# Loading the recurrence's first two weight tiles, and splitting the first, inside the attention stage's programs

## What was changed

The recurrence's Split is made before the attention, by a class of its own, on semaphores of its own that are cleared at the end of the layer. Its buffers have fixed addresses, which are those of the attention's weight buffers: the two raw ones lie over the attention's raw buffers 0 and 1, the parts, now interleaved high and low, over its raw buffers 2 and 3 and its parts. SyncE in the attention issues the loads of ("K", 0) and ("R", 0) once the attention's last tile in the same raw buffer is split. In the last head ScalarE makes the high part of ("K", 0), behind its two copies of the turned attention, and VectorE the low part, ahead of the last normalization. The same three instructions (two loads, and the split in two halves) are gone from the beginning of the recurrence.

```diff
@@ attention_stage, SyncE @@
             for n in range(len(items)):
                 split.load(sp, n)
 
+            for n in range(following.R):
+                sp.wait_ge(split.lo_out, last_use(n) + 1)
+                following.load(sp, n)
@@ attention_stage, ScalarE, in the loop over the heads @@
                     a.copy(attnT[:, r * HALF:(r + 1) * HALF], PS[:, 3 + r, :]).then_inc(turned_out, 1)
                 if ahead("Q", h + 2):
                     split.hi(act, ahead("Q", h + 2))
+                if h == DA_HEADS - 1:
+                    act.wait_ge(split.lo_out, len(items))
+                    following.hi(act, 0)
                 act.wait_ge(out_mm, h + 1)
@@ attention_stage, VectorE, in the loop over the heads @@
                 if ahead("Q", h + 2):
                     split.lo(dve, ahead("Q", h + 2))
+                if h == DA_HEADS - 1:
+                    following.lo(dve, 0)
                 dve.wait_ge(out_rstd, h + 1)
@@ new class @@
+class RecurrenceInputs:
+    def __init__(self, nc, sem, d):
...
+        self.split = split = Split(nc, sem, items, 2, 3)
+        self.place = nc.sbuf_base
+        raw = nc.alloc_sbuf_tensor_at("recurrence_raw", [P, split.R, D], F32, offset=self.place)
+        parts = nc.alloc_sbuf_tensor_at("recurrence_parts", [P, split.N, 2, D], F32R, offset=self.place + 4 * split.R * D)
+        split.raw = [raw[:, j, :] for j in range(split.R)]
+        split.high, split.low = ([parts[:, j, w, :] for j in range(split.N)] for w in range(2))
+
+    def take_place(self, ctx):
+        space = self.split.R + 2 * self.split.N
+        assert self.nc.sbuf_base == self.place
+        ctx.enter_context(self.nc.sbuf_tensor("recurrence_space", [P, space, D], F32))
@@ recurrence_stage @@
-        split = Split(nc, sem, items, 2, 3)
-        split.take_raw(ctx)
-        split.take_parts(ctx)
+        inputs.take_place(ctx)
@@ recurrence_stage, SyncE @@
-            for n in range(at["R", 5] + 1):
+            for n in range(split.R, at["R", 5] + 1):
                 split.load(sp, n)
@@ recurrence_stage, ScalarE @@
             chain.link(a.activation(m.attn_out[:, :, :], m.attn_out[:, :, :], ACT.Copy, scale=m.col("subln")))
-            split.hi(act, at["K", 0])
             decay_and_rate(0, 0)
@@ recurrence_stage, VectorE @@
-            split.lo(dve, at["K", 0])
             dve.wait_ge(preset, 2)
@@ layer @@
+            inputs = RecurrenceInputs(nc, semaphores(nc, ctx, "m_"), d)
+            attention_stage(nc, m, d, lora, inputs.split)
+            recurrence_stage(nc, m, d, lora, late, inputs)
```

More of the change, by code:

```diff
@@ L255, in product, with attention_stage @@
     return mm(out, left[1], right[0], start=False, stop=stop)
-def attention_stage(nc, m, d, lora):
+def attention_stage(nc, m, d, lora, following):
     PS, cols, keep, xh, xl = m.PS, m.cols, m.keep, m.xh, m.xl
@@ L297, in attention_stage, with last_use @@
         split.take_parts(ctx)
+        def last_use(slot):
+            return max(n for n in range(len(items)) if n % split.R == slot)
         vtok = sb("v_tokens", [P, NT, D])
@@ L648, in _, with item_of @@
                 v.tensor_scalar(onorm[:, :], PS[:, 2, P:2 * P], rstd, None, ALU.mult).then_inc(out_normed, 1)
-def recurrence_stage(nc, m, d, lora, late):
-    PS, xh, xl, cols, own_r, own_v = m.PS, m.xh, m.xl, m.cols, m.own_r, m.own_v
-    G = NT // 2
-    SLOTS = 9
-    QUARTER = S // 4
-    Y = m.mix_out
-    INST, NB = NT, CHUNK // BLOCK
-    with ExitStack() as ctx:
-        def sb(name, shape):
-            return ctx.enter_context(nc.sbuf_tensor(name, shape, F32))
-        sem = semaphores(nc, ctx, "r_")
+class RecurrenceInputs:
+    def __init__(self, nc, sem, d):
+        self.nc = nc
         w_in = tile_rows(d["w_in"][0])
         items, at = [], {}
-        def item(key, c0):
-            at[key] = len(items)
+        def item_of(kind, i):
+            at[kind, i] = len(items)
+            c0 = RW0 + "RKV".index(kind) * D + i * P
             items.append((w_in[:, :, c0:c0 + P], (KT, P), None))
-        def item_of(kind, i):
-            item((kind, i), RW0 + "RKV".index(kind) * D + i * P)
         for kind, i in (("K", 0), ("R", 0), ("R", 1), ("R", 2), ("R", 3), ("V", 0), ("R", 4), ("R", 5), ("R", 6),
@@ L695, in recurrence_stage, with sb @@
             items.append((src[:, k:k + 1, c0:c0 + D], (1, D), None))
+        self.at, self.last = at, LATE
+        self.split = split = Split(nc, sem, items, 2, 3)
[8 more added lines that the diff above has]
+        ctx.enter_context(self.nc.sbuf_tensor("recurrence_space", [P, space, D], F32))
+def recurrence_stage(nc, m, d, lora, late, inputs):
+    PS, xh, xl, cols, own_r, own_v = m.PS, m.xh, m.xl, m.cols, m.own_r, m.own_v
+    G = NT // 2
+    SLOTS = 9
+    QUARTER = S // 4
+    Y = m.mix_out
+    INST, NB = NT, CHUNK // BLOCK
+    with ExitStack() as ctx:
+        def sb(name, shape):
+            return ctx.enter_context(nc.sbuf_tensor(name, shape, F32))
+        sem = semaphores(nc, ctx, "r_")
+        split, at, LATE = inputs.split, inputs.at, inputs.last
         LATE_SLOT = [t + t // KT for t in range(len(LATE))]
         AFTER_LAST = 2
-        split = Split(nc, sem, items, 2, 3)
-        split.take_raw(ctx)
-        split.take_parts(ctx)
+        inputs.take_place(ctx)
         sig = sb("sigmoid_decay", [P, S])
@@ L2408, in layer @@
         with nc.sbuf_tensor("lora", [P, S], F32) as lora:
-            attention_stage(nc, m, d, lora)
-            recurrence_stage(nc, m, d, lora, late)
+            inputs = RecurrenceInputs(nc, semaphores(nc, ctx, "m_"), d)
+            attention_stage(nc, m, d, lora, inputs.split)
+            recurrence_stage(nc, m, d, lora, late, inputs)
             own_stage(nc, m, d, stored, sem, late, lora)
```

## The computation

```python
proj = x @ w_in[l]
da_q, da_k, da_v, rw_cols, gate_cols = _split_cols(proj, IN_SPLITS)
...
o = _diff_attention(da_q, da_k, da_v, lam, bias_table)       # 8 heads
o = _rms_norm(o, da_subln_g[l]) * (1.0 - lam_init)
y_da = o.reshape(B, S, DA_V) @ w_da_proj[l]
...
rw_cols = rw_cols + shift_mu[l] * (_token_shift(rw_cols) - rw_cols)
rw_r, rw_k, rw_v, rw_wd, rw_ad, rw_gd = _split_cols(rw_cols, ...)
w_log = -jax.nn.softplus(-(rw_w0[l] + jnp.tanh(rw_wd) @ rw_w2[l])) - 0.5
decay = jnp.exp(-jnp.exp(w_log))
a_ic = jax.nn.sigmoid(rw_a0[l] + rw_ad @ rw_a2[l])
...
y = _rwkv7_recurrence(r_h, heads(decay), k_h, v_h, -kk, kk * a_h)   # 16 heads of 64
...
mixed = jax.nn.sigmoid(gate_a) * y_da + jax.nn.sigmoid(gate_b) * y_rw
x = _layer_norm(DN_ALPHA * x + mixed @ w_mix_out[l], ln1_g[l], ln1_b[l])
```

## The kernel as it stood

| | before |
|---|---|
| time, median of 3 runs | 1191.92 us (1190.73 to 1192.58) |
| the profiled execution's own time | 1183.16 us |
| its span, slowest core (core 5) | 1181.4 us |
| spans of the 8 cores | 1167.1 to 1181.4 us |
| mean granted clock of the 8 cores | 0.946 to 0.959 |
| PE busy | 1041.1 us (88%) |
| PEld busy | 789.2 us (67%) |
| DVE busy | 611.6 us (52%) |
| ACT busy | 505.7 us (43%) |
| HBM read | 114.61 MB |

### Profiler output for the unedited kernel

One profiled execution on the slowest core, in us unless ns is written; L12 is line 12 of the kernel. 1 busy time (PEld: TensorE's weight loads), 2 busy tenths in 40 slices (PEclk: granted clock), 3 DMA queues, 4 the chain that ended last, 5 costly groups with the idle time before them and its releaser, 6 DMA issues. The chain is left out here.

```text
span 1181.4 us, 29758 instructions; the slowest of 8 cores (1167.1 to 1181.4 us)
## 1 busy us (share of the span) xinstructions
PE 1041.1 (88%) x11208; PEld 789.2 (67%) x11208; DVE 611.6 (52%) x977; ACT 505.7 (43%) x780; POOL 259.5 (22%) x689
## 2 busy tenths in 40 slices
PE   5999999998698999999999999997775889869995
PEld 4877778787486666666666666665554567657774
DVE  2212455554272545545454545455544467558886
ACT  3211143433544434443434443433443455547774
POOL 1000000000025454544435544443410100000000
PEclk9999999999799899989899999988888799999998
DMA  8611321200343222212112122224556566739992
GB/s 194 167 36 37 76 71 37 72 19 1 74 123 70 42 41 43 40 36 42 35 23 43 38 41 38 41 39 140 146 159 195 200 207 227 262 123 283 308 326 81
DMA packets 147785, 123.34 MB, mean 104 GB/s; under 512 B 71216, under 2 KB 120128, under 8 KB 147648
## 3 DMA queue, kind: packets, MB, share of 16 engines
q1 hardware_dynamic: 142656, 104.22, 31.9%
q10 hardware_dynamic: 2880, 10.49, 3.0%
q0 software_dynamic: 2112, 6.75, 2.4%
HBM read 114.61 MB, written 6.83 MB: 103 GB/s over the span
## 5 line engine op out<-in xcount | busy, mean ns | idle before, releaser
L253 PE MATMUL PS<-x_high,high 128*128 128x512 f32 (+2 forms) x544 | 220.8, 406 | 5.3 <-DVE low L240 5.2
L254 PE MATMUL PS<-x_low,high 128*128 128x512 f32 (+2 forms) x544 | 201.0, 369 | 0.0
L255 PE MATMUL PS<-x_high,low 128*128 128x512 f32 (+2 forms) x544 | 200.7, 369 | 0.0
L240 DVE TENSOR_TENSOR low<-raw,high 128x1024 fp32r<-128x1024 f32 x75 | 92.0, 1227 | 160.5 <-ACT high L234 160.4
L253 PEld LDWEIGHTS PS<-x_high,high 128*128 128x128 f32 x544 | 104.5, 192 | 33.3 <-issue 11.2
L240 DVE TENSOR_TENSOR low<-late_raw,high 128x1024 fp32r<-128x1024 f32 (+1 forms) x91 | 107.7, 1195 | 34.5 <-ACT high L234 31.5
L234 ACT CAST high<-raw 128x1024 fp32r<-128x1024 f32 x75 | 78.9, 1053 | 108.6 <-PE PS L255 51.5
L1856 POOL TENSOR_TENSOR substitution_term<-blocks_inverted,blocks 64x15 f32<-64x15 f32 (+7 forms) x240 | 86.3, 360 | 164.5 <-DMA blocks<-maps_out 132.1
L255 PEld LDWEIGHTS PS<-x_high,low 128*128 128x128 f32 x544 | 105.1, 193 | 17.9
L234 ACT CAST high<-late_raw 128x1024 fp32r<-128x1024 f32 (+1 forms) x91 | 93.3, 1032 | 47.7 <-PE PS L255 47.3
L254 PEld LDWEIGHTS PS<-x_low,high 128*128 128x128 f32 x544 | 105.4, 194 | 10.3 <-issue 0.5
(11 more groups left out here) (290 smaller groups left out, 1930.2 us busy)
## 6 DMA issues: line engine op xcount, KB each, us to landing
raw<-in_w_in SPq DMA_DIRECT2D x55, 512.0 KB, 4.6
late_raw<-in_w_ffn_in SPq DMA_DIRECT2D x31, 512.0 KB, 8.3
late_raw<-in_w_ffn_out SPq DMA_DIRECT2D x16, 512.0 KB, 9.6
late_raw<-in_w_ckv SPq DMA_DIRECT2D x14, 512.0 KB, 7.9
raw<-in_w_in ACTq DMA_DIRECT2D x12, 512.0 KB, 4.2
more_raw<-in_w_ffn_in SPq DMA_DIRECT2D x9, 512.0 KB, 6.4
raw<-in_xT SPq DMA_DIRECT2D x8, 512.0 KB, 8.7
maps_out<-update_maps SPq DMA_DIRECT2D x32, 128.0 KB, 2.6
```

The source lines that it names most:

```text
L240: self.nc.vector.tensor_tensor(low, self.view(self.raw, n % self.R, shape), high, ALU.subtract).then_inc(self.lo_out, 1)
L253: mm(out, left[0], right[0], start=start, stop=False)
L254: mm(out, left[0], right[1], start=False, stop=False)
L255: return mm(out, left[1], right[0], start=False, stop=stop)
```

## Measured

New time over old: 0.9951, so close to no change.

| | before | after |
|---|---|---|
| time, median of 6 runs each | 1192.18 us (1190.73 to 1193.13) | 1185.70 us (1185.24 to 1189.02) |
| ratio, with its 95% interval | | 0.9951 [0.9938, 0.9964] |
| time of the profiled execution | 1183.16 us | 1185.55 us |
| its span, slowest core | 1181.4 us (core 5) | 1183.6 us (core 1) |
| spans of the 8 cores | 1167.1 to 1181.4 us | 1169.1 to 1183.6 us |

The change gains 0.49%, or 5.8 us of 1192.18 by the ratio (4.3 to 7.4 by its interval); the two medians differ by 6.5 us. The two profiled executions stand the other way round, 1183.16 against 1185.55 us.

The account below looks back on a forecast made before the run. TensorE was taken as the bound around the stage boundary, waiting there for the first key tile. Wait -4.5, clock -0.5 and clearing +0.5 gave about -4.5 us: 1187.4 us, range 1185.0 to 1190.2.

Parts of the forecast that it names:

- The cause: Behind the barrier TensorE stands still 4.51 us for the first key tile's low part; this goes in full, on every core.
- this lead: In the attention, the load is issued when the last tiles are split, some 10 us ahead of need.
- the attention keeps its length: In the attention's tail, the high copy (1.05 us) and low part (1.23 us) fit into idle time, adding no length.
- The clock: Behind the barrier, without the hole, the clock rises somewhat sooner, worth 0 to 1 us; 0.5 taken.
- The added clearing: At the end of the layer, one more semaphore clearing with a barrier costs 0.5 us.
- The sum: Over the whole kernel, -4.5 - 0.5 + 0.5, about -4.5 us, giving 1187.4 us.
- Given back later?: Behind the first keys, everything hangs on them or on the two raw buffers' ring; little is given back.
- The slower-side story: Late split in the attention's last head delays squares and tanh some 3 us, lower clock later; about 1195 us, slower 0.04.

## Afterwards

### Why the prediction was right

**The cause.** The time fell because TensorE no longer stands idle for the first key tile of the recurrence, behind the barrier that ends the attention. On the median core the first key product starts 2.05 us after the beginning of the recurrence instead of 6.76, so 4.71 us are gained; I had forecast 4.51 from one core's row. With only the new places and semaphores, and load and split back in the recurrence, the kernel took 1.0004 [0.9963, 1.0046] of the time before, and the product started at 6.64 us: the layout does not shorten the wait. With the loads early and the split late it started at 4.15 us. So the early load gives 2.6 us (the DMA's part of the wait), the early split 2.1 us. The Trainium skill, "DMA: Bandwidth & Descriptors", section "Rules for kernel authors", says to issue a DMA early and wait on its semaphore late; the trace agrees: the high copy's wait of 2.63 us for its DMA is gone once the load is issued some 20 us ahead. On core 1 the issue of the two loads starts 23.3 us before the copy at 294.26:

```profile
270.97 3.90 SPq L227 DMA_DIRECT2D recurrence_raw<-in_w_in  x2
```

The prediction had put this lead at 10 us; the miss cost nothing, as either is more than the transfer takes (3.9 to 4.0 us from issue to landing on this core).

**What was added to the attention fits into idle time.** That step, by which the attention keeps its length, was right. ScalarE had 1.94 us idle where the 1.07 us copy went, and has 1.00 us left; VectorE's low part ended at 296.66 us, 0.9 us before the normalization. From the squares to the first small matmul it is 5.86 us, before 5.87.

**The clock.** Here the direction was right and the term was too small: forecast 0.5 us, measured 0.94. The second pair of small matmuls, which ends the first key half, starts 14.93 - 9.28 = 5.65 us earlier, and 5.65 - 4.71 = 0.94. The stretch at granted clock 0.5 (1.2 GHz) around the barrier shrank from 13.7 to 6.8 us on every core. That saves so little because much of the old stretch was the hole itself: of the 24 matmuls of the first key half 5.4 us ran at half clock before and 3.4 us after (medians of the eight cores), and half of these 2.0 us is 1.0. When the hole was kept and filled with ten full-size matmuls whose output is thrown away, half clock also lasted 6.8 us and the second pair started 2.55 us earlier with the weights no sooner. So at this place the hole costs its length and clock as well, and the two overlap: 2.55 us by clock alone, 4.71 by the wait, 5.65 together. The time of that kernel did not fall with it (1.0018 [1.0001, 1.0036] of the kernel before), and why is open; so the price of the clock is shown at the boundary and not in the time of the slowest core. The Trainium skill, "TensorE: Matmul & The Clock Gate", section "Part 1: The HAM clock gate (the 'warmup' mystery)", says that the clock gate follows how busy the PE has been recently; the full-size matmuls agree. With small matmuls on 64 rows in the hole instead, PE was busy through it, and half clock lasted 13.7 us as before; there the clock did not follow busy time as the profile counts it, and the measurement decides. The two fillings differ in rows, number format and count, so which of these matters is not shown.

**The added clearing.** Forecast 0.5 us, with no row behind it; measured 0.7. From the first issue of the output's store to the end of the span it is 1181.4 - 1177.18 = 4.22 us before and 1183.6 - 1178.83 = 4.77 after, so 0.55 us; and the time stands 1.94 us over the slowest span on average instead of 1.77, so 0.2 us more. The kernel with places and semaphores alone shows the same two numbers (4.80 and 1.97 us). Timeline of the kernel after, core 1, with the store that is meant:

```profile
1178.83 1.00 SPq L2050 DMA_DIRECT2D out_tokens<-x_tokens  x2
```

**The sum.** 5.6 - 0.7 = 4.9 us less, against 4.5 forecast (1187.4 us) and an interval of 4.3 to 7.4 measured, with the median at 1185.70 us. Forecast and sum lie inside; the run of the whole change on another chip gave 0.9965 [0.9931, 0.9999], or 4.2 us. The medians' 6.5 us are 1.6 more than the sum, and no step of the trace stands for that difference. The forecast's own 4.5 us came so near in part by luck: the wait, the clock and the clearing were each put too low, by 0.2, 0.4 and 0.2 us, and the last of these works against the other two.

**Given back later?** Little, as forecast, in the recurrence: it is 615.4 us long against 622.9 and, in a second trace of before, 621.4. The slower-side story, a late split that delays the tanh and a lower clock later on, did not come: the attention's tail is unchanged, and the lower clock in the last stage comes without the change too, as follows.

**Why the two profiled executions mislead.** The kernel after was traced at 1183.6 us and the kernel before at 1181.4, with a third stage of 262.2 against 254.3 us on the median core. Windows over the third stage, before (core 5):

```profile
927.80:1181.40 253.60, 216.61 (x973) 167.62 (x971) 179.62 (x184) 151.68 (x182) 4.57 (x8) 0.96 0.72 235
```

and after (core 1), with one short window of it:

```profile
920.40:1183.60 263.20, 227.21 (x973) 178.71 (x971) 180.09 (x184) 151.81 (x182) 4.64 (x9) 0.90 0.69 226
```

```profile
1082.00:1084.00 2.00, 2.00 (x9) 1.64 (x9) 1.48 (x2) 1.12 (x2) 0.00 (x0) 0.81 1.00 332
```

The same 973 matmuls take 10.6 us more at a mean clock of 0.90. The clock records of the trace after have 61 to 82 us at 0.81 on each core, those of before none. That the longer third stage is not the change's doing, three runs show. The kernel before with ten full-size matmuls added had 30 to 45 us of the level on all eight cores and a third stage of 256.0 to 260.2 us. The kernel with the layout alone had 262.5 to 264.2 us on four cores and 255.1 to 257.3 on the other four in one execution. And the whole change, run again, had 256.0 to 258.4 us on six of eight cores. That the change makes the level neither more nor less frequent, these single traces can't show.

### What to carry to other kernels

At the boundary of two stages look for the first operand that the second stage can't have before the barrier, and let the first stage fetch and prepare it in buffers that are already dead; the price is a place in the idle time of the engines that prepare it, which the timeline shows. Nearly half of the wait needs the preparation too, not the load alone. Judge a change of half a per cent by timed runs and by the distance between two instructions of one trace, never by the spans of two profiled executions. And a local gain is not yet a gain of the slowest core: the 2.55 us that the ten full-size matmuls won at the boundary did not show in the time.

### What the runs showed of the hardware that I had not expected

- The half-clock stretch around the barrier had one of three lengths: 13.7 us with the first key product at 6.6 to 6.8 us on the median core (and with small matmuls in the hole), 10.2 us with it at 4.15, and 6.8 us with it at 2.05 or with full-size matmuls in the hole; the length was the same on all eight cores of each trace.
- Four small matmuls on 64 rows at half clock, 7.03 us in their row and back to back with the pair ahead of them, kept PE at 100% and the clock at half. With ten full-size ones, 3.68 us, behind the pair the clock rose 4.5 to 5.9 us after the beginning of the recurrence.
- Besides 0.5 and 1 the records hold a level of 0.81, mostly in the last stage, from none to 111 us per core there. Cores share it in pairs: in the trace after, cores 0 and 1 had 79.3 us of it each, cores 2 and 3 81.9, cores 4 to 7 60.9. The Trainium skill, "TensorE: Matmul & The Clock Gate", section "Seeing it yourself", names a limiter that takes a whole die to 13/16. The level agrees, but not the whole die: in a second trace of the change cores 2 and 3 had 75 us of it in the last stage and cores 0 and 1 of the same die 30, and with small matmuls in the hole the two pairs had 111 us and none.
- One more set of semaphores to clear at the end of the layer, with its barrier, cost 0.7 us here.
